# Conditioning matmuls laid in four 32-column strips, and the turning of their sums moved behind the next step, in a hybrid decoder layer

## Chip, cores and metric

One NeuronCore of a Trainium2 chip runs the whole kernel. The metric is the device time of one execution in microseconds; the kernel before takes 1827.87 us, the median of three runs (1827.17 to 1829.53).

## What is computed

One layer of a hybrid decoder over 1024 prompt tokens and 8 sample tokens (T = 1032, D = 1024), in fp32. The change touches the conditioning alone: from 9 vectors c (one for the prompt, eight for the samples) six vectors of 1024 are made for each by a product with `w_ada` (1024 x 6144), and these shift, scale and gate the two sub-layers.

```python
def adaln(c, w_ada, b_ada):
    m = jnp.einsum('nd,de->ne', jax.nn.silu(c), w_ada) + b_ada
    return tuple(jnp.split(m[:, None, :], 6, axis=-1))
...
shift1, scale1, gate1, shift2, scale2, gate2 = ada
h = rms_norm(x, g_pre_mix) * (1.0 + scale1) + shift1
q, kv_c, kv_s, kv_w, g_nsa, u, g_merge = project_in(h, w_in)
```

The first stage needs shift1 and scale1 (2048 of the 6144 columns) before it can make h; the other four vectors are needed later.

## The kernel before

The program is written by hand as a row of blocks, each with one instruction list per engine and a barrier at its end. The change is in the first two.

**First stage (lines 282 to 488).** SyncE's queue loads c, the small vectors and `w_ada` in eight slices of 256 columns (1 MB each) into a ring of four buffers `wa`; slice c from the fifth on is asked for when step c - 4 has ended on TensorE (`ada_done`, line 326). Behind them on the same queue stand the first weights of the next stage's GEMM (`in_load`). ScalarE's queue loads x, and ScalarE squares it for the norm. TensorE transposes c and then makes eight steps of conditioning (`condition`, line 415): a step is 8 fp32 matmuls, one for each 128 rows of D, with the 9 columns of `cT` as stationary and a slice of 256 columns of `wa` as moving operand, all added up in one PSUM tile `adaP` of 9 x 256; there are two such tiles in turn. VectorE, when it has scaled x by its norm (lines 455 and 456), copies each sum to a row of `arow` (line 459), and when all eight are there TensorE turns them by 16 small transposes (line 422) into `tp[0]`, 9 columns for each 128 outputs. VectorE adds the bias and makes `ada` and `sc1`. Then follow 16 pieces of h: TensorE transposes x, VectorE scales and shifts it into a ring of four `htmp` (line 477), ScalarE rounds it to `h_hi` (line 351), and GpSimd (even pieces, line 392) or VectorE (odd ones, line 469) takes the rest, `h_lo`. ScalarE and GpSimd cut the first GEMM weights in two the same way (`in_hi`, line 168, and `in_lo`, line 172), and these stand on their queues ahead of the pieces of h. A piece e from the fifth on waits until the rest of piece e - 4 is taken.

**Second stage (lines 520 to 681).** A GEMM of 15 units of 128 columns of `w_in` (72 matmuls of 344 tokens each, line 202): every operand is cut into a part `hi` and a rest `lo` that fit the fast fp32r form, and three products make the result. Between the units stand the remaining 16 steps of conditioning, one behind each unit and the last behind the fifteenth. Here `w_ada` is cut in two as well: ScalarE rounds a slice into `wa_hi` (line 570), GpSimd subtracts it into `wa_lo` (line 575), and a step is 16 fp32r matmuls (lines 551 and 552): `c_st` holds the 9 columns of c twice, rounded and rest, so that one matmul with `wa_hi` gives 18 rows, and a second with `wa_lo` adds to the first 9. VectorE copies the 18 x 256 sum to `arow_rest` (line 640), and TensorE adds the two halves and turns them at once (`turn_ada`, line 562) by a matmul with `fold`, the sum of two blocks of the identity. The order on TensorE is GEMM unit u, turning of step u - 1, step u; at the end turning 14, step 15, turning 15. `wa_rest` has two buffers, and slice c is asked for when step c - 2 has ended; `wa_hi` has one, so the cut of slice c waits for step c - 1.

Of the kernel before, what the change touches and what calls it, by code (L numbers as in the profile page):

```python
# [21 lines left out]
P = 128  # L22
# [3 lines left out]
NS = 8  # L26
# [217 lines left out]
def hybrid_step(nc, x_prompt, x_sample, cache_cmp_kv, cache_sel_kv, state_win_kv, state_pool, page_table,  # L244
# [3 lines left out]
    with ExitStack() as root:  # L248
# [35 lines left out]
        with ExitStack() as st:  # L284
# [6 lines left out]
            arow = at("arow", [1 + NS, 2 * D])  # L291
# [7 lines left out]
            adaP = [psum(st, f"adaP{i}", [1 + NS, AC]) for i in range(2)]  # L299
# [13 lines left out]
            with nc.Block() as block:  # L313
# [43 lines left out]
                def _(pool):  # L357
# [4 lines left out]
                    for m in (causal, behind, cmask, dmask):  # L362
                        pool.memset(m[:], 0.0)
# [35 lines left out]
                def _(pe):  # L399
# [38 lines left out]
                def _(dve):  # L438
# [21 lines left out]
                    dve.wait_ge(adaT_done, 1)  # L460
# [59 lines left out]
        with ExitStack() as st:  # L520
# [7 lines left out]
            NC2 = 2 * (1 + NS)  # L528
            c_st = at("c_st", [P, KD, NC2], F32R)
            fold = at("fold", [NC2, 1 + NS])  # L530
            assert at.at[0] <= buf.CONSTS + 5 * buf.SLAB
            wa_lo = buf.slabs(2, wa_at)("wa_rest_lo", [P, 2, KD, AC], F32R)
            wa_hi = buf.slabs(5, 3 * 8192)("wa_rest_hi", [P, KD, AC], F32R)
            behind_arow = buf.tail
            arow = buf.small("arow_rest", [NC2, 2, AC])
            buf.tail = behind_arow
            adaP = psum(st, "ada_rest", [NC2, AC])
# [3 lines left out]
            wahi_ready, walo_ready, chi_ready, cst_ready = (sem(n) for n in ("wa_rest_hi_ready", "wa_rest_lo_ready", "c_hi_ready", "c_st_ready"))  # L541

            def condition(pe, c):

                pe.wait_ge(walo_ready, c + 1)
# [19 lines left out]
            def cut_ada_hi(act, c):  # L565

                act.wait_ge(wa_loaded[c % 2], 16 * (c // 2 + 1))
                if c:
                    act.wait_ge(ada_done, c)
                act.activation(wa_hi[:], wa[:, c % 2], ACT.Copy).then_inc(wahi_ready, 1)  # L570

            def cut_ada_lo(pool, c):

                pool.wait_ge(wahi_ready, c + 1)
                pool.tensor_tensor(wa_lo[:, c % 2], wa[:, c % 2], wa_hi[:].bitcast(F32), ALU.subtract).then_inc(walo_ready, 1)

            with nc.Block() as block:
# [2573 lines left out]
```

## Time and profile before

| | |
|---|---|
| median of three runs | 1827.87 us (1827.17 to 1829.53) |
| span of the profiled execution | 1832.0 us, 28742 instructions |
| first stage, until the first GEMM record | 71.70 us |
| second stage, until the next stage's first record | 71.70 to 294.39 us |
| busy: TensorE, VectorE, ScalarE, GpSimd | 1687.3, 1113.9, 689.5, 539.9 us |

The trace is one execution, taken with the profiler; its times are counted from its first instruction, and the span stands here for its own time, as no separate time of that execution is recorded. Matmul records overlap: each one includes the way of its last columns through the array, so the distance from start to start is what a matmul costs in a row of them, not its duration. The trace writes an fp32 matmul of the program as two records, and an fp32r matmul or a transpose as one.

### The profile page before, as it was taken

How to read it: one execution, taken by the hardware profiler on the slowest of the kernel's cores; microseconds unless marked ns; L12 is line 12 of the kernel's file. 1: busy time of each engine (PE TensorE's matmuls, PEld its weight loads, DVE VectorE, ACT ScalarE, POOL GpSimd, SP SyncE). 2: the span in 40 equal slices, each digit the busy share in tenths (PEclk: the TensorE clock that was granted, in tenths of full speed). 3: DMA queues.
4: the chain of work that ended last, by engine and by line, in shares of the span. 5: the costliest groups of instructions: out<-in, count | busy, mean ns of one | idle time of the engine just before them, and what ended most of it. 6: DMA issues, size and time to landing. Idle time of an engine off the chain costs nothing. (4 is left out here: it accounts for less than half of the span.)

```text
span 1832.0 us, 28742 instructions
## 1 busy us (share of the span) xinstructions
PE 1687.3 (92%) x11500; PEld 1559.9 (85%) x11500; DVE 1113.9 (61%) x1843; ACT 689.5 (38%) x1298; POOL 539.9 (29%) x326
## 2 busy tenths in 40 slices
PE   6899997899999999998999887999999899999986
PEld 2699995688878887776999887999999799999985
DVE  2412114635667887763435477777777888888755
ACT  3312213234455565652324343333333333343322
POOL 1554541100000000000234445322221666666621
PEclk9899997689999999998999897999999999999998
DMA  9244434411111010012640232254455654333331
GB/s 300 75 122 104 111 109 111 126 46 47 47 32 43 28 39 28 24 50 86 204 141 35 69 114 73 77 162 139 128 155 163 215 189 142 128 128 128 116 116 70
DMA packets 211818, 193.24 MB, mean 105 GB/s; under 512 B 47014, under 2 KB 179218, under 8 KB 211650
## 3 DMA queue, kind: packets, MB, share of 16 engines
q1 hardware_dynamic: 203971, 181.18, 32.5%
q10 hardware_dynamic: 7718, 10.29, 1.7%
q8 instruction: 88, 1.44, 0.3%
q14 instruction: 41, 0.33, 0.1%
HBM read 143.83 MB, written 49.92 MB: 106 GB/s over the span
## 5 line engine op out<-in xcount | busy, mean ns | idle before, releaser
L1257 PE MATMUL gate_ps<-h_hi,gate_w_cut 128*128 128x344 f32 x768 | 228.7, 346 | 7.3 <-ACT gate_sum L1380 5.1
L2397 POOL TENSOR_TENSOR s_w_lo<-s_w_raw,s_w_hi 128x512 fp32r<-128x512 f32 x84 | 122.6, 1466 | 310.6 <-DVE s_w_raw L2882 254.3
L2141 ACT ACTIVATE s_w_hi<-s_w_raw 128x512 fp32r<-128x512 f32 x196 | 115.0, 624 | 180.2 <-DVE s_w_raw L2882 108.1
L2671 PE MATMUL ff_acc<-fq_hi,s_w_hi 128*128 128x258 f32 x784 | 160.1, 286 | 13.9 <-DVE yq L3023 7.2
L2671 PE MATMUL ff_acc<-fq_hi,s_w_lo 128*128 128x258 f32 x784 | 159.0, 284 | 0.0
L2671 PE MATMUL ff_acc<-fq_lo,s_w_hi 128*128 128x258 f32 x784 | 158.8, 284 | 0.0
L1257 PEld LDWEIGHTS gate_ps<-h_hi,gate_w_cut 128*128 128x128 f32 x768 | 142.7, 195 | 14.4 <-ACT gate_sum L1380 7.7
L3023 DVE TENSOR_TENSOR yq<-yq,ff_acc 128x516 f32<-128x516 f32 x180 | 122.3, 685 | 40.3 <-PE ff_acc L2671 37.9
L1448 DVE TENSOR_TENSOR p_lo<-pT,p_hi 128x512 fp32r<-128x512 f32 (+1 forms) x148 | 101.4, 686 | 69.6 <-ACT p_hi L1364 69.1
L1353 ACT ACTIVATE prob<-scores,bias 128x640 f32<-128x640 f32 (+7 forms) x192 | 106.0, 558 | 99.3 <-DVE bias L1421 50.1
L1559 POOL MEMSET qz<- 128x576 f32 x1 | 0.6, 584 | 467.5 <-POOLq L130 467.5
L2671 PEld LDWEIGHTS ff_acc<-fq_hi,s_w_hi 128*128 128x128 f32 x784 | 122.3, 191 | 16.0 <-DVE s_w_lo L2890 8.5
L2403 POOL TENSOR_TENSOR fq_lo<-fq_raw,fq_hi 128x1032 fp32r<-128x1032 f32 x49 | 133.0, 2739 | 5.7 <-ACT fq_hi L2169 5.7
L2890 DVE TENSOR_TENSOR s_w_lo<-s_w_raw,s_w_hi 128x512 fp32r<-128x512 f32 x112 | 130.6, 1188 | 0.0
L2882 DVE TENSOR_TENSOR s_w_raw<-s_w_raw,s_w_raw 128x512 f32<-128x512 f32 x112 | 106.4, 950 | 38.1 <-DMA s_w_raw<-in_w_ff_dram 33.9
L1364 ACT ACTIVATE p_hi<-pT 128x512 fp32r<-128x512 f32 (+1 forms) x148 | 88.1, 595 | 99.6 <-PE pT L1307 98.4
L1257 PE MATMUL gate_ps<-h_lo,gate_w_cut 128*128 128x344 f32 x384 | 125.2, 326 | 0.0
L2671 PEld LDWEIGHTS ff_acc<-fq_lo,s_w_hi 128*128 128x128 f32 x784 | 122.4, 191 | 0.0
L2671 PEld LDWEIGHTS ff_acc<-fq_hi,s_w_lo 128*128 128x128 f32 x784 | 122.2, 191 | 0.0
L172 POOL TENSOR_TENSOR w_lo<-w_raw,w_hi 128x512 fp32r<-128x512 f32 (+1 forms) x31 | 56.4, 1822 | 208.8 <-ACT w_hi L168 142.6
L1307 PE MATMUL pT<-ident,prob 128*128 128x128 f32 (+1 forms) x592 | 91.8, 278 | 0.4 <-DVE prob L1441 0.4
L2671 PE MATMUL ff_acc<-S_lo,s_w_hi 128*128 128x258 f32 x448 | 90.7, 284 | 0.0
(405 smaller groups left out, 4454.7 us busy)
## 6 DMA issues: line engine op xcount, KB each, us to landing
s_w_raw<-in_w_ff_dram SPq DMA_DIRECT2D x120, 256.0 KB, 5.0
fq_raw<-f_pairs SPq DMA_DIRECT2D x49, 516.0 KB, 7.1
wa_rest<-in_w_ada_dram SPq DMA_DIRECT2D x16, 1024.0 KB, 5.4
f_pairs<-f_stage SPq DMA_DIRECT2D x14, 1032.0 KB, 4.6
f_pairs<-f_stage SPq DMA_DIRECT2D x14, 774.0 KB, 7.5
gate_spill<-gate_sum SPq DMA_DIRECT2D x48, 172.0 KB, 1.9
gates<-gate_spill SPq DMA_DIRECT2D x16, 516.0 KB, 4.9
wa<-in_w_ada_dram SPq DMA_DIRECT2D x8, 1024.0 KB, 9.7
```

What stands on the lines that cost most here:

```text
L1257: last = pe.matmul(gps[:, 0:CH], gw_cut[:, 1 - u % 2, a, k], h[:, k, c * CH:(c + 1) * CH], start=(k == 0 and n == 0), stop=(k == KD - 1 an ...
L1307: last = pe.transpose(pT[t % RING][0:m, g * P:(g + 1) * P], prob[:, g, c:c + m], ident[:])
L1353: last = act.activation(prob[:, k, to:to + m], ps[:, c0:c0 + m], ACT.Exp, bias=bias[:, par, k, which:which + 1], accum_out=total[:, par, k ...
L1364: act.activation(p_hi[0:m, t % RING], pT[t % RING][0:m, :], ACT.Copy).then_inc(phi_ready, 1)
L1448: dve.tensor_tensor(p_lo[0:m, t % RING], pT[t % RING][0:m, :], p_hi[0:m, t % RING].bitcast(F32), ALU.subtract)\
L2141: act.activation(w_hi[s][:], w_raw[s][:], ACT.Copy).then_inc(ws_hi, 1)
L2397: pool.tensor_tensor(w_lo[s][:], w_raw[s][:], w_hi[s][:].bitcast(F32), ALU.subtract).then_inc(ws_lo_pool, 1)
L2403: pool.tensor_tensor(fq_lo[g % 2][i][:], fq_raw[g % 2][i][:], fq_hi[g % 2][i][:].bitcast(F32), ALU.subtract)\
L2671: last = pe.matmul(to[:, c], a, x[:, c * HQ:(c + 1) * HQ], start=(first and k == 0 and n == 0), stop=(k == len(xs) - 1 and n == 2), skip_g ...
L2882: dve.tensor_tensor(w_raw[slot_of[b, name]][:], w_raw[slot_of[b, left]][:], w_raw[slot_of[b, right]][:], ALU.subtract)\
L2890: dve.tensor_tensor(w_lo[s][:], w_raw[s][:], w_hi[s][:].bitcast(F32), ALU.subtract).then_inc(ws_lo_dve, 1)
L3023: dve.tensor_tensor(y, y, x, ALU.add).then_inc(st_dve, 1)
```

## The change

In both stages the stationary operand is c padded with zeros to 32 columns (`c_pad`, `c_st`, now plain fp32), and the matmul for the k-th 128 rows of D writes output partitions 32 (k mod 4) to 32 (k mod 4) + 31. The sum tile becomes 128 x 256: four strips of 32 partitions, each holding the sum over two of the eight k. The turning is a matmul with `fold` (128 x 9), the sum of the four 32-column blocks of the identity, which adds the four strips and turns them in one go.

In the first stage the turning is no longer done once at the end but step by step, two matmuls for step c - 1 behind step c. In the second stage the cuts of `w_ada` on ScalarE and GpSimd are gone, the step reads the loaded slice directly, and it has 8 fp32 matmuls in place of 16 fp32r ones.

```diff
@@ first stage, TensorE
                         for k in range(KD):
-                            last = pe.matmul(adaP[c % 2][:], cT[:, k], wa[:, c % NR, k], start=(k == 0), stop=(k == KD - 1))
+                            z = k % STRIPS * STRIP
+                            last = pe.matmul(adaP[c % 2][z:z + STRIP], c_pad[:, k], wa[:, c % NR, k], start=(k < STRIPS),
+                                             stop=(k >= KD - STRIPS), skip_group_check=True)
                         last.then_inc(ada_done, 1)
+
+                    def turn_ada(c):
+
+                        pe.wait_ge(arow_ready, c + 1)
+                        for n in range(c * AC // P, (c + 1) * AC // P):
+                            last = pe.matmul(tp[0][:, n * 16:n * 16 + 1 + NS], arow[:, n * P:(n + 1) * P], fold[:], start=True, stop=True)
+                        last.then_inc(adaT_done, 1)
 
                     for c in range(NA):
                         condition(c)
-                    pe.wait_ge(arow_ready, NA)
-                    for n in range(2 * KD):
-                        last = pe.transpose(tp[0][:, n * 16:n * 16 + 1 + NS], arow[:, n * P:(n + 1) * P], ident[0:1 + NS, 0:1 + NS])
-                    last.then_inc(adaT_done, 1)
+                        if c:
+                            turn_ada(c - 1)
+                    turn_ada(NA - 1)
@@ first stage, VectorE
-                    dve.tensor_copy(cT[:], tp[0][:, 0:KD * 16].rearrange("p (k n) -> p k n", k=KD)[:, :, 0:1 + NS]).then_inc(cT_ready, 1)
+                    turned = tp[0][:, 0:KD * 16].rearrange("p (k n) -> p k n", k=KD)[:, :, 0:1 + NS]
+                    dve.tensor_copy(cT[:], turned)
+                    dve.tensor_copy(c_pad[:, :, 0:1 + NS], turned)
                     dve.wait_ge(consts_ready, 1)
+                    dve.tensor_reduce(fold[:], ident[:].rearrange("p (g c) -> p c g", g=STRIPS)[:, 0:1 + NS], AX.X, ALU.add)\
+                       .then_inc(cT_ready, 1)
@@ second stage, a step on TensorE
-                pe.wait_ge(walo_ready, c + 1)
+                pe.wait_ge(wa_loaded[c % 2], 16 * (c // 2 + 1))
...
                 for k in range(KD):
-                    pe.matmul(adaP[:], c_st[:, k], wa_hi[:, k], start=(k == 0), stop=False, skip_group_check=True)
-                    last = pe.matmul(adaP[0:1 + NS], c_st[:, k, 0:1 + NS], wa_lo[:, c % 2, k], start=False, stop=(k == KD - 1),
-                                     skip_group_check=True)
+                    z = k % STRIPS * STRIP
+                    last = pe.matmul(adaP[z:z + STRIP], c_st[:, k], wa[:, c % 2, k], start=(k < STRIPS),
+                                     stop=(k >= KD - STRIPS), skip_group_check=True)
@@ second stage, ScalarE and GpSimd
-                    act.activation(c_st[:, :, 0:1 + NS], cT[:], ACT.Copy).then_inc(chi_ready, 1)
-                    cut_ada_hi(act, 0)
-                    for u in range(NU):
-                        if u + 2 < NU:
-                            g.cut_hi(act, u // 2 + 1, u % 2)
-                        cut_ada_hi(act, u + 1)
+                    for u in range(NU - 2):
+                        g.cut_hi(act, u // 2 + 1, u % 2)
...
-                    cut_ada_lo(pool, 0)
-                    for u in range(NU):
-                        if u + 2 < NU:
-                            g.cut_lo(pool, u // 2 + 1, u % 2)
-                        cut_ada_lo(pool, u + 1)
+                    for u in range(NU - 2):
+                        g.cut_lo(pool, u // 2 + 1, u % 2)
```

The first place is TensorE's list in the first stage, from the transposes of c to the transposes of x. Before, all 64 matmuls of the conditioning stand ahead of the turning:

```order
L402 MATMUL tp<-ident,vrow 128x84
L405 MATMUL tp<-ident,crow 128x9 x8
L415 MATMUL adaP<-wa,cT 9x256 x64
L422 MATMUL tp<-ident,arow 128x9 x16
L430 MATMUL tp<-ident,xt 128x128 x64
```

In the change the list there reads:

```order
L406 MATMUL tp<-ident,vrow 128x84
L409 MATMUL tp<-ident,crow 128x9 x8
L420 MATMUL adaP<-wa,c_pad 32x256 x16
L428 MATMUL tp<-fold_78,arow 128x9 x2
L420 MATMUL adaP<-wa,c_pad 32x256 x8
L428 MATMUL tp<-fold_78,arow 128x9 x2
...
L420 MATMUL adaP<-wa,c_pad 32x256 x8
L428 MATMUL tp<-fold_78,arow 128x9 x4
L442 MATMUL tp<-ident,xt 128x128 x64
```

Two steps run first, and from then on the two turning matmuls of a step stand behind the step that follows it; each of these waits for VectorE's copy.

The second place is the end of the second stage on TensorE, from the last GEMM unit to the barrier. Before, with the step's eight pairs shortened to their first:

```order
L202 MATMUL in_acc<-h_hi,w_lo 128x344 x3
L562 MATMUL ada_turned<-fold,arow_rest 128x9 x2
L551 MATMUL ada_rest<-wa_rest_hi,c_st 18x256
L552 MATMUL ada_rest<-wa_rest_lo,c_st 9x256
...
L562 MATMUL ada_turned<-fold,arow_rest 128x9 x2
L551 MATMUL ada_rest<-wa_rest_hi,c_st 18x256
L552 MATMUL ada_rest<-wa_rest_lo,c_st 9x256
...
L562 MATMUL ada_turned<-fold,arow_rest 128x9 x2
```

In the change:

```order
L202 MATMUL in_acc<-h_hi,w_lo 128x344 x3
L577 MATMUL ada_turned<-fold,arow_rest 128x9 x2
L567 MATMUL ada_rest<-wa_rest,c_st 32x256 x8
L577 MATMUL ada_turned<-fold,arow_rest 128x9 x2
L567 MATMUL ada_rest<-wa_rest,c_st 32x256 x8
L577 MATMUL ada_turned<-fold,arow_rest 128x9 x2
```

The order of steps and turnings is the same; each step has 8 matmuls of the program in place of 16, and reads `wa_rest` itself.

## Rows read from the trace of the kernel before

**Rows 1.** The page's head and its busy time of TensorE.
```profile
span 1832.0 us, 28742 instructions
...
PE 1687.3 (92%) x11500; PEld 1559.9 (85%) x11500; DVE 1113.9 (61%) x1843; ACT 689.5 (38%) x1298; POOL 539.9 (29%) x326
```

**Rows 2.** Timeline of PE, first stage: start, length, what, and idle time before it.
```profile
18.05 9.53 PE L415 MATMUL adaP<-wa,cT 128*9 128x256 f32 x32 [7.46 <-DMA wa<-in_w_ada_dram]
28.86 20.88 PE L415 MATMUL adaP<-wa,cT 128*9 128x256 f32 x96 [1.28 <-DVE arow L459]
50.25 1.16 PE L422 MATMUL tp<-ident,arow 9*128 9x9 f32 x16 [0.51 <-DVE arow L459]
```

**Rows 3.** Timeline of DVE, first stage.
```profile
28.31 0.74 DVE L459 COPY arow<-adaP 9x256 f32<-9x256 f32 x2
32.51 0.41 DVE L459 COPY arow<-adaP 9x256 f32<-9x256 f32 x1 [3.47 <-PE adaP L415]
35.97 0.41 DVE L459 COPY arow<-adaP 9x256 f32<-9x256 f32 x1 [3.04 <-PE adaP L415]
...
52.11 2.37 DVE L477 TENSOR_SCALAR htmp<-tp,sc,ada 128x512 f32<-128x512 f32 x3
...
55.41 1.52 DVE L477 TENSOR_SCALAR htmp<-tp,sc,ada 128x512 f32<-128x512 f32 x2
```

**Rows 4.** Table of stretches, first stage; behind the counts: clock, DMA share, GB/s.
```profile
27.60:31.50 3.90, 2.64 (x13) 1.17 (x14) 1.45 (x4) 0.00 (x0) 0.00 (x0) 1.00 1.01 342
```

**Rows 5.** Timeline of PE, second stage, around the first two steps.
```profile
85.36 0.62 PE L202 MATMUL in_acc<-h_hi,w_lo 128*128 128x344 f32 x3
85.82 0.28 PE L551 MATMUL ada_rest<-wa_rest_hi,c_st 128*18 128x256 f32 x1
...
87.68 0.64 PE L202 MATMUL in_acc<-h_hi,w_hi 128*128 128x344 f32 x3
...
99.14 0.61 PE L562 MATMUL ada_turned<-fold,arow_rest 18*128 18x9 f32 x4
99.67 0.29 PE L551 MATMUL ada_rest<-wa_rest_hi,c_st 128*18 128x256 f32 x1
```

**Rows 6.** Timeline of all engines, end of the second stage.
```profile
282.07 1.91 ACT L570 ACTIVATE wa_rest_hi<-wa_rest 128x2048 fp32r<-128x2048 f32 x1 [11.94 <-PE ada_rest L552]
282.48 0.61 PE L562 MATMUL ada_turned<-fold,arow_rest 18*128 18x9 f32 x4 [0.51 <-DVE arow_rest L640]
...
284.06 4.49 POOL L575 TENSOR_TENSOR wa_rest_lo<-wa_rest,wa_rest_hi 128x2048 fp32r<-128x2048 f32 x1 [9.25 <-ACT wa_rest_hi L570]
288.61 0.40 PE L551 MATMUL ada_rest<-wa_rest_hi,c_st 128*18 128x256 f32 x1 [5.52 <-POOL wa_rest_lo L575]
...
291.79 0.42 PE L552 MATMUL ada_rest<-wa_rest_lo,c_st 128*9 128x256 f32 x1
```

**Rows 7.** Table of stretches, the last step; columns as in rows 4.
```profile
288.60:292.00 3.40, 3.39 (x16) 2.14 (x16) 0.00 (x0) 0.00 (x0) 0.00 (x0) 0.50 0.00 0
```

**Rows 8.** Timeline of SyncE's queue and PE, the loads of cache pages.
```profile
283.06 4.17 SPq L514 DMA_DIRECT2D ck<-in_cache_cmp_kv_dram  x4
...
301.49 1.11 PE L994 MATMUL sh_tp<-ident,ck 128*128 128x128 f32 x4
```

**Rows 9.** Timeline of SyncE's queue, first stage.
```profile
35.96 0.37 SPq L326 DMA_DIRECT2D wa<-in_w_ada_dram  x1
36.37 6.82 SPq L162 DMA_DIRECT2D w_raw<-in_w_in_dram  x4
```

**Rows 10.** Timeline of ACT and POOL, first stage.
```profile
44.41 1.06 ACT L168 ACTIVATE w_hi<-w_raw 128x1024 fp32r<-128x1024 f32 x1 [22.96 <-DMA w_raw<-in_w_in_dram]
45.55 4.66 POOL L172 TENSOR_TENSOR w_lo<-w_raw,w_hi 128x1024 fp32r<-128x1024 f32 x2 [39.91 <-ACT w_hi L168]
...
53.66 1.28 POOL L392 TENSOR_TENSOR h_lo<-htmp,h_hi 128x512 fp32r<-128x512 f32 x1 [3.46 <-ACT h_hi L351]
```

**Rows 11.** Groups by line, 0 to 300 us: busy, mean ns of one, idle time before.
```profile
L551 PEld LDWEIGHTS ada_rest<-wa_rest_hi,c_st 128*18 128x18 f32 x128 | 12.8, 100 | 9.4 <-POOL wa_rest_lo L575 5.6
```

More of the change, by code:

```diff
@@ L290, in hybrid_step @@
             htmp = at("htmp", [P, 4, 512])
-            arow = at("arow", [1 + NS, 2 * D])
+            STRIP = 32
+            STRIPS = P // STRIP
+            arow = at("arow", [P, 2 * D])
+            c_pad = at("c_pad", [P, KD, STRIP])
+            fold = at("fold0", [P, 1 + NS])
             sq = at("sq", [P, D])
@@ L298, in hybrid_step @@
             tp = [psum(st, f"tp{i}", [P, 512]) for i in range(3)]
-            adaP = [psum(st, f"adaP{i}", [1 + NS, AC]) for i in range(2)]
+            adaP = [psum(st, f"adaP{i}", [P, AC]) for i in range(2)]
             vec_loaded, c_loaded, xs_loaded = sem("vec_loaded"), sem("c_loaded"), sem("xs_loaded")
@@ L361, in _ @@
                     pool.memset(ones[:], 1.0)
-                    for m in (causal, behind, cmask, dmask):
+                    for m in (causal, behind, cmask, dmask, c_pad):
                         pool.memset(m[:], 0.0)
@@ L459, in _ @@
                         dve.tensor_copy(arow[:, c * AC:(c + 1) * AC], adaP[c % 2][:]).then_inc(arow_ready, 1)
-                    dve.wait_ge(adaT_done, 1)
+                    dve.wait_ge(adaT_done, NA)
                     chain.then_wait(dve.tensor_tensor(ada[:, 0:2 * KD], tp[0][:, 0:2 * KD * 16].rearrange("p (n c) -> p n c", c=16)[:, :, 0:1 + NS], vecs[:, 0:2 * KD].unsqueeze(2).broadcast_to([P, 2 * KD, 1 + NS]), ALU.add))
@@ L527, in hybrid_step @@
             wa = at("wa_rest", [P, 2, KD, AC])
-            NC2 = 2 * (1 + NS)
-            c_st = at("c_st", [P, KD, NC2], F32R)
-            fold = at("fold", [NC2, 1 + NS])
+            STRIP = 32
+            STRIPS = P // STRIP
+            c_st = at("c_st", [P, KD, STRIP])
+            fold = at("fold", [P, 1 + NS])
             assert at.at[0] <= buf.CONSTS + 5 * buf.SLAB
-            wa_lo = buf.slabs(2, wa_at)("wa_rest_lo", [P, 2, KD, AC], F32R)
-            wa_hi = buf.slabs(5, 3 * 8192)("wa_rest_hi", [P, KD, AC], F32R)
             behind_arow = buf.tail
-            arow = buf.small("arow_rest", [NC2, 2, AC])
+            arow = buf.small("arow_rest", [P, 2, AC])
             buf.tail = behind_arow
-            adaP = psum(st, "ada_rest", [NC2, AC])
+            adaP = psum(st, "ada_rest", [P, AC])
             adaT = psum(st, "ada_turned", [P, AC // P, 1 + NS])
@@ L540, in hybrid_step @@
             ada_done, arow_ready, adaT_done, ada_taken = (sem(n) for n in ("ada_rest_done", "arow_rest_ready", "ada_rest_turned", "ada_rest_taken"))
-            wahi_ready, walo_ready, chi_ready, cst_ready = (sem(n) for n in ("wa_rest_hi_ready", "wa_rest_lo_ready", "c_hi_ready", "c_st_ready"))
+            cst_ready = sem("c_st_ready")
             def condition(pe, c):
-                pe.wait_ge(walo_ready, c + 1)
+                pe.wait_ge(wa_loaded[c % 2], 16 * (c // 2 + 1))
                 if c:
@@ L563, in turn_ada @@
                 last.then_inc(adaT_done, 1)
[L565 to L575, printed above, removed]
             with nc.Block() as block:
@@ L648, in take_ada @@
                            .then_inc(ada_taken, 1)
-                    dve.wait_ge(chi_ready, 1)
-                    dve.tensor_tensor(c_st[:, :, 1 + NS:NC2], cT[:], c_st[:, :, 0:1 + NS].bitcast(F32), ALU.subtract)
-                    dve.tensor_tensor(fold[:], ident[0:NC2, 0:1 + NS], ident[0:NC2, 1 + NS:NC2], ALU.add).then_inc(cst_ready, 1)
+                    dve.memset(c_st[:, :, 1 + NS:STRIP], 0.0)
+                    dve.tensor_copy(c_st[:, :, 0:1 + NS], cT[:])
+                    dve.tensor_reduce(fold[:], ident[:].rearrange("p (g c) -> p c g", g=STRIPS)[:, 0:1 + NS], AX.X, ALU.add)\
+                       .then_inc(cst_ready, 1)
                     for u in range(NU):
```

## The prediction

> **What bounds the kernel now.** I read the head of the page first: a span of 1832.0 us in which TensorE (PE) is busy 92% [rows 1]. So a microsecond taken off PE's queue is a microsecond off the end, unless another engine or a transfer is the next to be late. The two stages that the change touches lie one after the other at the start (0 to 71 us, 71 to 294 us), and everything behind them waits at barriers for them, so I add up what each gives back.
>
> First stage: PE starts the conditioning when the first slice of the weights lands (18.05) and then works almost without a break until the transposes of x begin; 32 records take it to 27.58 and 96 more run from 28.86 to 49.74 [rows 2]. The copies that VectorE (DVE) makes behind each step are 3.45 us apart (32.51, 35.97) [rows 3], so a step of 16 records at full speed costs 3.45 us, 216 ns a record. The weights' transfers fill the DMA engines up to 31.5 us (share 1.01) [rows 4]; from there on PE is the bound, as the later slices are asked for only when PE has freed a buffer.
>
> Second stage: 15 units of GEMM, each followed by a step of conditioning of 16 matmuls in 1.86 us (85.82 to 87.68), and from the second unit on a turning of 0.53 us (99.14 to 99.67) [rows 5]. PE has no idle time inside. At the end the sixteenth step waits for ScalarE and GpSimd to cut its weights: PE ends its turning at about 283.0, idles 5.52 us until 288.61 and ends the step at about 292.0 [rows 6]. In that step the granted clock is 0.50, the level of 1.2 GHz, right behind that idle time [rows 7].
>
> **What decides.** Each step is now 8 fp32 matmuls of 32 stationary columns, each into its own quarter of the output partitions. The trace writes an fp32 matmul of the program as two records, so this is the 16 records of the first stage again. Nothing in the trace shows what two matmuls in different strips do beside each other. One end is the row itself: the strips take turns, 3.45 us a step [rows 3]. The other end is all four side by side, a quarter of that, 0.87 us; the turning of before, 16 small matmuls with their loads in 1.16 us [rows 2], says that records and loads can be started every 70 ns or so, hence I take 1.0 us for this end. Below 0.87 nothing can go, since each strip still does four records of 216 ns.
>
> Between them I choose **two at a time**. The two records of one matmul follow each other and need the same strip, so the second waits a full 216 ns for the first. If records start in the order of the program, as all rows here do, the next strip's first record can run only beside this second one. Then the records of neighbouring strips overlap in pairs: nine slots of 216 ns, 1.95 us a step.
>
> The Trainium skill ("TensorE: Matmul & The Clock Gate", Part 3) has matmuls start and end strictly in program order, also across tiles, which is this mechanism; the trace agrees as far as it goes, with all records of PE in program order and no two tiles to compare. The same part gives 2.38 times for three column tiles, which no run here shows; with the same share for four tiles that would be an estimate of 3.2 times, a step of 1.1 us and a total of 1801 us, were each matmul one record.
>
> **The change part by part, with steps of 1.95 us.**
>
> *Loop of the second stage.* 15 steps of 1.95 in place of 1.86: +1.4 us. The ends are 15 x (1.0 - 1.86) = -12.9 and 15 x (3.45 - 1.86) = +23.9. The turning keeps its four records and 128 stationary columns, only with 128 rows in place of 18: 0. The switch from the GEMM's shape to the narrow one costs nothing now: the last three records of the GEMM start at 85.36 and the narrow ones at 85.82, 0.15 for each of the three [rows 5]; I take 0 for the strips too. The Trainium skill ("TensorEngine Tiling (Array Packing)", Key Properties) says that a change of tiling mode drains TensorE; by the tail of a record (a narrow one lasts 0.28 at a pitch of 0.116, so 0.16) that would be an estimate of two drains a step, about +5 us over the loop. The rows do not show one in before, where the shape changes as often.
>
> *Cuts that go.* ScalarE loses 16 cuts of weights and GpSimd 16 (1.91 and 4.49 us in the last unit) [rows 6]. A unit lasts 13.85 us (85.82 to 99.67) [rows 5], so inside the loop both end long before PE needs them, and this gives 0 there; nor does PE wait for the GEMM's own weights, whose cuts get freer queues.
>
> *Tail of the second stage.* The sixteenth step now needs only its weights (loaded a unit earlier) and the copy of step 14, so it follows the turning directly: 283.0 + 1.95 in place of 292.0 [rows 6], -7.05 us. Of this 5.5 is the wait for the cuts and the rest the step, which no longer starts at half clock. With 1.0 it is -8.0, with 3.45 it is -5.5. The loads of cache pages that start behind step 14 lose as much of their lead, which is 18.4 us today (issued from 283.06, used at 301.49) [rows 8]; they keep 11 us: 0.
>
> *First stage.* DVE first copies a sum when it has scaled x, at 28.31 [rows 3]. In both kernels the third step therefore can't start before 28.7, and the faster first two steps give nothing but an idle PE. From there: turning of step 0 (0.55, as in the second stage), step 2 until 31.3, turning, step 3 until 33.8. The eighth slice of the weights is asked for then, in place of 35.96, and the first GEMM's weights right behind (now 36.37) [rows 9]: 2.2 us earlier. If PE has fallen to half speed in its idle time, as at 288.61, a step costs twice as much, 3.9, and the eighth slice is asked for no earlier than now. What is late next is GpSimd: it cuts these GEMM weights until 45.55 + 4.66 = 50.2 [rows 10], 2.2 us earlier 48.0, and only then makes its first h_lo (1.28), which the fifth htmp waits for because the ring has four. That htmp started at 55.41 + 0.76 = 56.2 [rows 3]; it can now start at 48.0 + 1.3 = 49.3, or at 51.5 with PE at half speed. So the stage gives -6.9 to -4.7, and I take **-5.7**. The conditioning itself is ready before that. Today its last slice is there by 44.41, when the GEMM's weights, asked for behind it, are cut [rows 10], so by 42.2 with the shift; step, copy, turning and the 0.7 from turning to first htmp (51.41 to 52.11) [rows 2, 3] make 45.9, against the 48.0 of GpSimd. With four strips at a time the eighth slice is asked for at 31.5 to 33.3 and the stage gives about -8; in turns, a step costs 3.45 + 0.53 in place of 3.45, and two turnings of 0.53 stand at the end in place of a copy and 1.16 [rows 2]: +2.3.
>
> The first two steps run partly at half speed today, 0.30 us a record (9.53 for 32) [rows 2] against 0.216 later; they are covered by DVE. The zeroed padding, the second copy of c and the sum of the identity's blocks (three small instructions, under 1 us) lie before 18.05, while PE waits for the weights: 0 as long as that wait of 7.46 us lasts [rows 2].
>
> **Sum.** +1.4 - 7.05 - 5.7 = -11.3 us. The rows are from one execution of 1832.0 us span, 4.1 us above the median of the three timed runs (1827.87); the terms are differences, so I take them from the median: **1816.5 us**. With the bounds of this case alone (loop -1.8 to +2.9, for a step of 1.74, one slot fewer, to 2.05; first stage -6.9 to -4.7) it is 1812 to 1819.
>
> **Rivals.**
> *All four strips at a time.* For it: nothing in the program forbids it, and the strips share neither columns nor output partitions. Against it: the paired records. -12.9 - 8.0 - 8.0 = -28.9, so 1799; at the bare 0.87 us a step 1797.
>
> *Pairs, but each strip waits for its own weights.* If a strip's load is not pulled ahead over a waiting matmul, about 100 ns are added at each change of strip (a load of 18 columns lasts 100) [rows 11]: 317 ns a matmul, 2.54 us a step. Loop +10.2, tail -6.5, first stage about -4: 1827.5, no change.
>
> *The strips take turns.* The change then does not do what it says; one fp32 matmul at a time, 3.45 us a step, in place of the 1.86 that the cut weights cost. +23.9 - 5.5 + 2.3 = +20.7: 1849. It decides from about 320 ns a matmul, where the loop's loss eats the tail and the first stage. For it: every fp32 row of before has this pitch. Against it: there all matmuls use the same columns, so they could not show anything else.
>
> **Chances.** Two at a time 0.34, four at a time 0.30, strips that wait for weights 0.16, in turns 0.20. About 0.2%, 3.7 us, is what a measurement of this kernel can tell from no change. The first two cases are faster; of the third 0.04 is faster, 0.07 the same, 0.05 slower; the last is slower. Faster 0.68, same 0.07, slower 0.25. The range leaves out the case of turns (0.20) and runs from the bare quarter, 1797, to the upper side of the third case, 1832. Faster holds most of the chance; the likeliest case's own range is the 1812 to 1819 above.
>
> **What would show it.** In the changed profile: the distance from the first strip matmul to the next GEMM record in a unit (1.95 us; 1.0, 2.54 or 3.45 for the rivals); the sixteenth step right behind the turning, with the clock at 1.00; the eighth slice's issue near 33.8 us; GpSimd's first h_lo as what the fifth htmp waits for; the first GEMM record near 66 in place of 71.70. I am wrong if a step takes over 2.2 or under 1.7 us, if the GEMM's records behind the strips are stretched, or if the stage after the tail gives the gain back.

## The result, and the profile after

| | before | after |
|---|---|---|
| median | 1827.52 us (1825.80 to 1829.53, 4 runs) | 1804.52 us (1802.18 to 1805.52, 4 runs) |
| ratio, 95% interval | | 0.9871 [0.9856, 0.9886] |
| span of the profiled execution | 1832.0 us | 1803.7 us |
| first GEMM record | 71.70 us | 68.74 us |
| first step of the second stage | 85.82 us | 81.61 us |
| turning 14 | 282.48 us | 263.93 us |
| first record of the third stage | 294.39 us | 269.12 us |

The change makes the kernel 23.0 us faster, twice the 11.3 that were forecast. The spans of the two traces differ by 28.3. In every run some 1.8 us lie around the span, so the profiled execution of before took about 1833.8, 6.3 above its median, and the one of after (1805.52) lies 1.0 above its own; this is the 5.3 by which the traces differ more than the medians.

The page's head and its row of busy times, kernel after; they answer to [rows 1].

```profile
span 1803.7 us, 28730 instructions
...
PE 1656.8 (92%) x11516; PEld 1538.4 (85%) x11516; DVE 1116.3 (62%) x1846; ACT 658.2 (36%) x1281; POOL 467.9 (26%) x311
```

GpSimd (POOL) has lost 72 us of work and ScalarE (ACT) 31, the cuts that went; TensorE has lost 30.5, and it is still the engine that sets the pace.

Timeline of TensorE in the second stage of the kernel after, around the first two steps (start, length, what, count); they answer to [rows 5].

```profile
81.06 0.62 PE L202 MATMUL in_acc<-h_hi,w_lo 128*128 128x344 f32 x3
81.61 1.07 PE L567 MATMUL ada_rest<-wa_rest,c_st 128*32 128x256 f32 x16
82.61 0.75 PE L202 MATMUL in_acc<-h_hi,w_hi 128*128 128x344 f32 x3
...
94.09 0.51 PE L577 MATMUL ada_turned<-fold,arow_rest 128*128 128x9 f32 x4
94.53 1.07 PE L567 MATMUL ada_rest<-wa_rest,c_st 128*32 128x256 f32 x16
```

A step now takes 1.00 us from its first record to the next GEMM record (81.61 to 82.61), in place of 1.86, and a turning 0.44 from its first record to the step's (94.09 to 94.53) in place of 0.53. A unit has shrunk from 13.85 to 12.92. From the first step to turning 14 there are 15 steps and 14 turnings: 15 x 0.86 + 14 x 0.09 = 14.2 us, and the traces show 196.66 before and 182.32 after, 14.34 less.

The end of the second stage on TensorE and SyncE's queue (SPq), kernel after, up to the third stage's first record; it answers to [rows 6, 8].

```profile
263.93 0.61 PE L577 MATMUL ada_turned<-fold,arow_rest 128*128 128x9 f32 x4 [0.55 <-DVE arow_rest L637]
...
264.47 1.07 PE L567 MATMUL ada_rest<-wa_rest,c_st 128*32 128x256 f32 x16
264.50 4.17 SPq L530 DMA_DIRECT2D ck<-in_cache_cmp_kv_dram  x4
...
266.09 0.82 PE L577 MATMUL ada_turned<-fold,arow_rest 128*128 128x9 f32 x4 [0.55 <-DVE arow_rest L637]
...
269.12 0.59 PE L954 MATMUL sh_tp<-ident,cnewT 128*8 128x128 f32 x2 [2.21 <-PEq L581]
```

The sixteenth step follows turning 14 directly; the wait of 5.52 for GpSimd is gone. From turning 14 to the third stage it is 5.19 us in place of 11.91, 6.72 less. But TensorE now idles 2.21 at the barrier: SyncE is still busy issuing the four loads of cache pages, until 264.50 + 4.17 = 268.67, when all other engines are done.

Timeline of TensorE in the first stage, kernel after; it answers to [rows 2].

```profile
17.99 1.94 PE L420 MATMUL adaP<-wa,c_pad 128*32 128x256 f32 x16 [7.27 <-DMA wa<-in_w_ada_dram]
20.91 1.94 PE L420 MATMUL adaP<-wa,c_pad 128*32 128x256 f32 x16 [0.98 <-DMA wa<-in_w_ada_dram]
28.80 1.02 PE L428 MATMUL tp<-fold,arow 128*128 128x9 f32 x4 [5.95 <-DVE arow L475]
29.75 1.94 PE L420 MATMUL adaP<-wa,c_pad 128*32 128x256 f32 x16
31.62 1.02 PE L428 MATMUL tp<-fold,arow 128*128 128x9 f32 x4
...
43.85 1.94 PE L420 MATMUL adaP<-wa,c_pad 128*32 128x256 f32 x16
45.72 1.88 PE L428 MATMUL tp<-fold,arow 128*128 128x9 f32 x8
```

The same step that takes 1.00 us in the second stage takes 1.87 here (29.75 to 31.62), and a turning 0.95 in place of 0.44: TensorE runs at half speed through the whole conditioning, in one unbroken row from 28.80 to 47.6. (The column of the granted clock reads 1.00 there; the pitch of the records is what tells the speed.)

SyncE's queue in the first stage, kernel after; it answers to [rows 9].

```profile
31.75 3.19 SPq L330 DMA_DIRECT2D wa<-in_w_ada_dram  x2
34.98 6.97 SPq L162 DMA_DIRECT2D w_raw<-in_w_in_dram  x4
```

The weights of the first GEMM are asked for at 34.98, 1.39 earlier than before.

GpSimd and VectorE in the first stage, kernel after; the rows answer to [rows 3, 10].

```profile
44.30 4.67 POOL L172 TENSOR_TENSOR w_lo<-w_raw,w_hi 128x1024 fp32r<-128x1024 f32 x2 [38.42 <-ACT w_hi L168]
...
47.97 1.09 DVE L478 SCALAR_TENSOR_TENSOR sc<-ada,vecs 128x72 f32<-128x72 f32 x1
49.10 1.53 DVE L493 TENSOR_SCALAR htmp<-tp,sc,ada 128x512 f32<-128x512 f32 x2
```

The first htmp starts at 49.10, 3.01 earlier than the 52.11 of before, and from it to the first GEMM record it is 19.6 us in both kernels. So the 2.96 us that the first stage gives were gained before the first htmp, and nothing was gained or lost behind it. Right ahead of it stands `sc`, a tiny operation that took 0.23 before and 1.09 here; it ends (49.06) as GpSimd's cut ends (48.97).

Together: -2.96 - 14.34 - 6.72 = -24.0 us, against -23.0 between the medians. The first unit of the GEMM was a further 1.25 shorter in the trace of after (68.74 to 81.61 against 71.70 to 85.82). That is no work of the change: the GEMM starts at half speed in all traces, and TensorE reached full speed 6.1 us after its first record in before and 3.0 in after, while the traces of the eleven experiments below lie anywhere from 3.2 to 6.1. From the third stage's first record to the end the thirteen traces take 1530.1 to 1537.6 us, before the longest (after: 1534.6). So the sum of the rows can agree with the medians to a few us and no better.

### The profile page after: what moved, and what is told of

It is laid out like the page before. It is cut to its first block and busy times, and to the rows that moved or that the text cites. A ratio compares the mean times of both kernels' runs of the same rounds, so it can differ in the third digit from the quotient of the medians.

```text
span 1803.7 us, 28730 instructions
## 1 busy us (share of the span) xinstructions
PE 1656.8 (92%) x11516; PEld 1538.4 (85%) x11516; DVE 1116.3 (62%) x1846; ACT 658.2 (36%) x1281; POOL 467.9 (26%) x311
## 5 line engine op out<-in xcount | busy, mean ns | idle before, releaser
L2669 PEld LDWEIGHTS ff_acc<-fq_hi,s_w_hi 128*128 128x128 f32 x784 | 122.7, 191 | 14.3 <-DVE s_w_lo L2888 7.5
L168 ACT ACTIVATE w_hi<-w_raw 128x1024 fp32r<-128x1024 f32 (+1 forms) x23 | 20.9, 909 | 210.4 <-PE in_acc L202 155.6
```

What stands on the lines that cost most here:

```text
L2669: last = pe.matmul(to[:, c], a, x[:, c * HQ:(c + 1) * HQ], start=(first and k == 0 and n == 0), stop=(k == len(xs) - 1 and n == 2), skip_g ...
```

## The experiments

In the expectation of experiment 3 theory A is that each strip works off its own records, four strips beside each other, and B the prediction's, that records start in the order of the program; in that of experiment 4 A is the same, and B a fixed cost of a step. Each edit is shown against the changed kernel; `...` stands for lines left out. A ratio is to the kernel before on the same chip, with its 95% interval.

**1. Which stage gives how much.** The first keeps the first stage of before, the second keeps the second stage of before.

```diff
@@ e1: first stage as before
-                            last = pe.matmul(adaP[c % 2][z:z + STRIP], c_pad[:, k], wa[:, c % NR, k], start=(k < STRIPS),
...
+                            last = pe.matmul(adaP[c % 2][:], cT[:, k], wa[:, c % NR, k], start=(k == 0), stop=(k == KD - 1))
...
@@ e2: second stage as before
-                    last = pe.matmul(adaP[z:z + STRIP], c_st[:, k], wa[:, c % 2, k], start=(k < STRIPS),
...
+                    pe.matmul(adaP[:], c_st[:, k], wa_hi[:, k], start=(k == 0), stop=False, skip_group_check=True)
...
```

> The change in the second stage alone; the first stage is as before. Theory (four strips run side by side, a step 1.00 us): the loop gives 14.3 us and the tail 6.7, so 1807 to 1808, nine tenths of the gain. Rival (what the first stage moves changes the second as well, as its weights come earlier): under 18 us of gain, above 1810.

> The change in the first stage alone; the second stage is as before. Theory: its steps and turnings run at half speed, 1.88 and 0.95 us, so that TensorE stays the bound; the first GEMM record comes near 68.7 in place of 71.70 and the time is about 1824.5. Rival (the stage gives the 7 to 8 us that were counted for four strips at a time, and the profile of the change shows an unlucky execution): first record near 64, 1820.

Measured: the second stage alone 1807.37 us, ratio 0.9888 [0.9860, 0.9916], 21.3 us; the first stage alone 1824.97, ratio 0.9984 [0.9970, 0.9997], 3.7 us. They add up to 25.0, and the whole change gave 23.0; the intervals (15.4 to 25.6 us and 0.5 to 5.5) are too wide to rule out that the halves depend on each other by a few us, but no such dependence shows. The second stage gives most of the gain, and the first stage's gain is as small as its trace says (first GEMM record at 68.87).

**2. All matmuls in one strip.** The cuts stay away and the operand stays 32 columns wide, but every matmul of a step in the second stage writes partitions 0 to 31; the sum tile, its copy and `fold` shrink to 32 rows with it.

```diff
-                    z = k % STRIPS * STRIP
-                    last = pe.matmul(adaP[z:z + STRIP], c_st[:, k], wa[:, c % 2, k], start=(k < STRIPS),
-                                     stop=(k >= KD - STRIPS), skip_group_check=True)
+                    last = pe.matmul(adaP[:], c_st[:, k], wa[:, c % 2, k], start=(k == 0), stop=(k == KD - 1),
+                                     skip_group_check=True)
...
```

> As the change, but all 8 matmuls of a step in the second stage write the same 32 partitions. Theory (the gain is that of the strips): a step takes 16 records in turn, 3.45 us; against the change 15 x 2.45 + 2.45 = +39 us, so about 1844, slower than before. Rival (the gain is that of the cuts taken off ScalarE and GpSimd): the step lasts longer but the time stays under 1827.5.

Measured: 1844.24 us against 1828.69, 15.6 us slower than before, ratio 1.0088 [1.0059, 1.0117]. For the second stage this is the rival "in turns": its +23.9 and -5.5, with the -3.0 that the first stage measured, give +15.4. That the sum meets the 15.6 so closely is partly luck: by the trace the loop, from the first step to turning 14, grew by 26.7 (223.37 against 196.66) and the tail shrank by 5.5, and the rest of this trace ran 2.7 shorter than that of before. The gain is therefore not the cuts that went; without the strips the change loses. Timeline of TensorE in the first step of this kernel:

```profile
82.89 3.64 PE L566 MATMUL ada_rest<-wa_rest,c_st 128*32 128x256 f32 x16
86.46 0.74 PE L202 MATMUL in_acc<-h_hi,w_hi 128*128 128x344 f32 x3
```

**3. The strips in another order.** The same eight matmuls in the same four strips, but the two of a strip stand next to each other: 0 0 1 1 2 2 3 3 in place of 0 1 2 3 0 1 2 3. If records start in the order of the program, the four records of strip 0 now hold everybody up.

```diff
-                    z = k % STRIPS * STRIP
-                    last = pe.matmul(adaP[z:z + STRIP], c_st[:, k], wa[:, c % 2, k], start=(k < STRIPS),
-                                     stop=(k >= KD - STRIPS), skip_group_check=True)
+                    z = k // 2 * STRIP
+                    last = pe.matmul(adaP[z:z + STRIP], c_st[:, k], wa[:, c % 2, k], start=(k % 2 == 0),
+                                     stop=(k % 2 == 1), skip_group_check=True)
```

> As the change, but in the second stage neighbouring k share a strip: the strips of the 8 matmuls are 0 0 1 1 2 2 3 3 in place of 0 1 2 3 0 1 2 3. Theory A (each strip works off its own records, whatever stands between them in the program): a step stays at 1.00 to 1.1 us and the time at 1804 to 1806. Theory B (records start in the order of the program and one that waits for its strip holds up those behind it): four records in a row for a strip, thirteen slots of 216 ns, 2.8 us and more a step, about 1804.5 + 16 x 1.8 = 1833.

Measured: 1803.78 us, ratio 0.9871 [0.9843, 0.9898], as the change itself. Timeline of TensorE, first step of this kernel:

```profile
82.61 1.09 PE L567 MATMUL ada_rest<-wa_rest,c_st 128*32 128x256 f32 x16
83.63 0.59 PE L202 MATMUL in_acc<-h_hi,w_hi 128*128 128x344 f32 x2
```

The step is 1.02 us. B falls. A closer look at the first 0.09 us of the same step, in this kernel and then in the change (PE's timeline of a window of 0.12 us, with the records that are under way in it):

```profile
82.36 0.31 PE L202 MATMUL in_acc<-h_hi,w_lo 128*128 128x344 f32 x1
82.61 0.44 PE L567 MATMUL ada_rest<-wa_rest,c_st 128*32 128x256 f32 x4
```

```profile
81.37 0.31 PE L202 MATMUL in_acc<-h_hi,w_lo 128*128 128x344 f32 x1
81.61 0.42 PE L567 MATMUL ada_rest<-wa_rest,c_st 128*32 128x256 f32 x4
```

In both, four records are under way at once, behind the last one of the GEMM.

**4. Two strips.**

```diff
-                    z = k % STRIPS * STRIP
-                    last = pe.matmul(adaP[z:z + STRIP], c_st[:, k], wa[:, c % 2, k], start=(k < STRIPS),
-                                     stop=(k >= KD - STRIPS), skip_group_check=True)
+                    z = k % 2 * STRIP
+                    last = pe.matmul(adaP[z:z + STRIP], c_st[:, k], wa[:, c % 2, k], start=(k < 2),
+                                     stop=(k >= KD - 2), skip_group_check=True)
...
```

> As the change, but the second stage uses two strips, each with four of the eight matmuls. Theory A (each strip works off its own records, 216 ns each): eight rounds, 1.73 us, and the 0.13 that a step of four strips lasts beyond its four rounds, so 1.86 us a step, the same as the cut weights cost before; against the change 16 x 0.86 = +14 us, about 1818. Theory B (a fixed cost a step hides the number of strips): a step stays near 1.0 and the time near 1804.

Measured: 1820.43 us in one run, the kernel before 1828.25 on the same chip; the step takes 1.85 us, as theory A said. Timeline of TensorE, first step:

```profile
82.25 1.92 PE L567 MATMUL ada_rest<-wa_rest,c_st 128*32 128x256 f32 x16
84.10 0.74 PE L202 MATMUL in_acc<-h_hi,w_hi 128*128 128x344 f32 x3
```

The starts of the single records, read from the traces of these four kernels in ns from the step's first:

| strips | starts of the records | next GEMM record |
|---|---|---|
| one | 0, 240, then every 216 | 3571 |
| two | 0, 7; 240, 247; ... 1535, 1542 | 1851 |
| four, 0 1 2 3 0 1 2 3 | 0, 7, 13, 20; 240 to 260; 456 to 476; 672 to 692 | 1001 |
| four, 0 0 1 1 2 2 3 3 | 0, 13, 27, 40; 240 to 280; 457 to 496; 672 to 712 | 1021 |

A step is as many rounds as a strip has records (16, 8, 4), 240 ns the first and 216 each other one, and some 0.1 us at its end. In the last row the first four records of the program all belong to strip 0, and yet four records start within 40 ns: a strip's second record waits for its first, as the row of one strip shows, and the other strips don't wait with it.

**5. The turnings at the end.** In the first stage all steps first, then all turnings, as before the change.

```diff
                     for c in range(NA):
                         condition(c)
-                        if c:
-                            turn_ada(c - 1)
-                    turn_ada(NA - 1)
+                    for c in range(NA):
+                        turn_ada(c)
```

> As the change, but in the first stage all turnings stand behind the eighth step, as before the change. At half speed a step costs 1.88 and a turning 0.95 us in the profile of the change. Theory (TensorE at half speed is the bound): steps 2 to 7 follow each other or their transfers until about 41.5, then eight turnings at half speed take 7.6 us, so the turning ends near 49 in place of 47.6 and the first GEMM record comes near 70 in place of 68.7: moving the turnings is worth about 1.5 us. Rival (steps without turnings between them bring the speed up): the turnings take half, the first record comes at 66 to 67.

Measured: 1807.13 us in one run; the change on the same chip 1804.81 (1803.51 to 1806.01), so 2.3 later, with the first GEMM record at 70.10 in place of 68.74. Timeline of TensorE in its first stage, and below it the table of stretches (each stretch and its length; busy time of TensorE, its weight loads, VectorE, ScalarE and GpSimd; then granted clock, DMA share, GB/s):

```profile
29.09 5.40 PE L420 MATMUL adaP<-wa,c_pad 128*32 128x256 f32 x64 [6.04 <-DVE arow L474]
36.44 1.07 PE L420 MATMUL adaP<-wa,c_pad 128*32 128x256 f32 x16 [1.95 <-DMA wa<-in_w_ada_dram]
40.52 1.94 PE L420 MATMUL adaP<-wa,c_pad 128*32 128x256 f32 x16 [3.01 <-DMA wa<-in_w_ada_dram]
42.39 7.00 PE L428 MATMUL tp<-fold,arow 128*128 128x9 f32 x32
```

```profile
28.00:36.00 8.00, 5.40 (x64) 2.85 (x64) 2.97 (x7) 0.00 (x0) 0.00 (x0) 1.00 1.01 317
...
48.00:53.00 5.00, 4.87 (x23) 4.29 (x23) 2.66 (x5) 1.26 (x2) 1.32 (x2) 0.50 0.00 0
```

Four steps back to back take 5.40, so the speed did rise among them (the step at 36.44 takes 1.07). Then TensorE waits for weights, the clock falls to 0.50, and the last step and all 32 turning records run at half speed. Moving the turnings is worth about 1.4 us by the first GEMM record. The expectation's 70 came true, but not by its way: it had every step at half speed, and the steps that ran at full speed met the transfers instead.

**6. TensorE kept at work.** Eight extra matmuls, whose result nobody uses, stand where TensorE waits for VectorE's first copy.

```diff
                         condition(c)
+                        if c == 1:
+                            pe.wait_ge(wa_loaded[2], 16)
+                            for n in range(8):
+                                pe.matmul(tp[2][:, 0:AC], ident[:], wa[:, 2, n], start=True, stop=True)
```

> As the change, with 8 more fp32 matmuls of 128 columns in the first stage, between step 1 and the first turning, where TensorE idles; their results go nowhere. Theory (the stage gives 3 us in place of 8 because its steps and turnings run at half speed, behind an idle TensorE): if they bring the speed up, a step takes 1.0 and a turning 0.5 us, the eighth slice is asked for near 32 in place of 34.57 and the first GEMM record comes near 64: about 4 us under the change, 1800. Rival (the stage is held by the transfers and GpSimd, whatever TensorE's speed): first GEMM record between 68 and 69, time as the change.

Measured: 1805.83 us, ratio 0.9866 [0.9842, 0.9891], no different from the change. Timeline of TensorE in its first stage:

```profile
23.87 5.43 PE L436 MATMUL tp<-wa,ident 128*128 128x256 f32 x16 [1.08 <-DMA wa<-in_w_ada_dram]
...
29.57 1.07 PE L420 MATMUL adaP<-wa,c_pad 128*32 128x256 f32 x16
...
37.71 1.93 PE L420 MATMUL adaP<-wa,c_pad 128*32 128x256 f32 x16 [1.89 <-DMA wa<-in_w_ada_dram]
```

SyncE's queue in it:

```profile
32.66 8.64 SPq L162 DMA_DIRECT2D w_raw<-in_w_in_dram  x4
```

Four steps now run at full speed and the weights of the GEMM are asked for at 32.66 in place of 34.98. Then the transfers are the bound: step 6 waits 1.89 for its slice, and behind that wait TensorE is slow again. The first GEMM record comes at 66.20, 2.5 earlier, and the first unit of this execution was one of the long ones (14.0 us). So by this trace full speed from here on is worth 2.5 us before the transfers take over; the medians don't show it.

**7. The copies on ScalarE.** VectorE copies the sums only when it has scaled x, at 28.3; ScalarE is free then. Here it makes the copies of the first stage, and SyncE waits for the scaling of x before it loads the GEMM's weights.

```diff
@@ ScalarE
+                    for c in range(NA):
+                        act.wait_ge(ada_done, c + 1)
+                        act.activation(arow[:, c * AC:(c + 1) * AC], adaP[c % 2][:], ACT.Copy).then_inc(arow_ready, 1)
                     in_hi(act)
@@ VectorE
-                    for c in range(NA):
-                        dve.wait_ge(ada_done, c + 1)
-                        dve.tensor_copy(arow[:, c * AC:(c + 1) * AC], adaP[c % 2][:]).then_inc(arow_ready, 1)
@@ SyncE
+                    sp.wait_ge(x_scaled, 1)
                     in_load(sp)
```

> As the change, but in the first stage ScalarE copies the sums of the conditioning in place of VectorE, which is busy with the norm and with scaling x until 28.3; the loads of the GEMM's first weights wait for that scaling. Theory (from 22.9 to 28.8 the stage waits for VectorE's first copy alone): step 2 starts when its slice has landed, near 24, the transfers no longer pause, and the first GEMM record comes 3 to 5 us before that of the change, near 64.5: about 1800.5. Rival (behind the copies the transfers are the bound at once, and at half speed a step and a turning last as long as a slice's transfer, so nothing is won): first GEMM record within 1 us of 68.7.

Measured: 1800.89 us, ratio 0.9846 [0.9827, 0.9866]. TensorE, GpSimd and VectorE in its first stage:

```profile
23.96 1.94 PE L424 MATMUL adaP<-wa,c_pad 128*32 128x256 f32 x16
...
43.05 4.68 POOL L172 TENSOR_TENSOR w_lo<-w_raw,w_hi 128x1024 fp32r<-128x1024 f32 x2 [37.14 <-ACT w_hi L168]
...
43.75 1.74 DVE L479 SCALAR_TENSOR_TENSOR sc<-ada,vecs 128x72 f32<-128x72 f32 x1
45.53 1.53 DVE L494 TENSOR_SCALAR htmp<-tp,sc,ada 128x512 f32<-128x512 f32 x2
```

The third step starts at 23.96 in place of 29.75, the first htmp at 45.53 and the first GEMM record at 65.72, 3.0 earlier. The steps still take 1.87. And `sc` again takes long, 1.74, until 45.49, when the first of GpSimd's two cuts is done (45.39).

**8. Two cache pages in place of four.** Only the first page, two loads, is asked for ahead of the barrier; the other behind it.

```diff
                     sp.wait_ge(ada_done, NU)
-                    for n in range(2):
-                        load_compressed_pages(sp, n)
+                    load_compressed_pages(sp, 0)
...
+                    load_compressed_pages(sp, 1)
                     for n in range(2, NS):
```

> As the change, but the loads of the second sample's cache pages are issued by SyncE at the start of the third stage and no longer at the end of the second. Theory (the barrier behind the second stage waits for SyncE, which is still issuing these four loads): the idle time ahead of the third stage's first record falls from 2.21 to about 1.1 us and the stage begins 1.1 us sooner after the last turning. Rival (the barrier waits for something else): 2.2 us stay.

Measured: 1800.83 us in one run. Timeline of its tail, SyncE's queue and TensorE:

```profile
265.06 0.61 PE L577 MATMUL ada_turned<-fold,arow_rest 128*128 128x9 f32 x4 [0.55 <-DVE arow_rest L636]
...
265.63 1.94 SPq L530 DMA_DIRECT2D ck<-in_cache_cmp_kv_dram  x2
...
267.22 0.61 PE L577 MATMUL ada_turned<-fold,arow_rest 128*128 128x9 f32 x4 [0.55 <-DVE arow_rest L636]
...
268.91 0.59 PE L954 MATMUL sh_tp<-ident,cnewT 128*8 128x128 f32 x2 [1.08 <-PEq L581]
```

The idle time at the barrier falls from 2.21 to 1.08: the 1.1 us were SyncE's. From turning 14 to the third stage it is now 3.85 us (265.06 to 268.91), 8.06 less than the 11.91 of before. One run can't show 1.1 us in the total; the row shows it.

**9. Both of the last two together, and the change once more beside it.** The edits are those of 7 and 8; the second kernel is the change unaltered.

> Two of the edits together: ScalarE copies the sums of the first stage, and the second sample's pages are loaded at the start of the third stage. Theory (they act in different stages and add up): 3 us sooner at the first GEMM record and 1.1 us at the barrier behind the second stage, 4 us under the change. Rival (the third stage waits for the later pages): 3 us.

> The change itself, unaltered, beside the other two: 1803 to 1806, to compare with on the same chip.

Measured on one chip: both edits 1799.11 us (1796.99 to 1802.92), ratio 0.9853 [0.9828, 0.9877]; the change 1804.81, ratio 0.9886 [0.9866, 0.9905]. The version with both edits is 5.7 us under the change (each of its four runs is below all four of the change, 1803.51 to 1806.01) and 27 under the kernel before. The two traces show 2.9 of the 5.7 at the first GEMM record (65.64 against 68.56) and 1.3 from turning 14 to the third stage (3.85 against 5.17); the other 1.5 lie within the scatter of these runs.

## Why the prediction was wrong

**Steps of the second stage: wrong, and this is the miss.** The step that failed is "two at a time": "If records start in the order of the program, as all rows here do, the next strip's first record can run only beside this second one." All rows of before had one place in the array, where order and waiting for the place can't be told apart. Experiment 3 tells them apart: a strip's second record holds up its own strip only. What happened is the rival "four at a time", 1.00 us a step as it said, from four rounds of 216 ns. The term was +1.4 us and measured -14.3, of which about 13 are the steps and the rest the turnings; the rival had -12.9. These 15.7 us are more than the whole miss of 11.7 (23.0 measured, 11.3 forecast), as the first stage gave less than its term. The wide range, 1797 to 1832, does hold the 1804.5, but only because it was drawn around this rival too; the likeliest case's own 1812 to 1819 does not. Nor was the rival's total right part by part: its 1799 had -8.0 for the tail and -8.0 for the first stage, which gave 6.72 and 2.96.

The Trainium skill ("TensorE: Matmul & The Clock Gate", Part 3) has matmuls start and end strictly in program order across tiles; experiment 3 differs, with four starts within 40 ns where the program's first four records belong to one strip. The Trainium skill ("TensorEngine Tiling (Array Packing)", Key Properties) says that tiles work independently, and the table of starts agrees with that. I gave weight to the first sentence and left out the second.

**Drain at the switch of shape: taken as 0, about 0.2 us a step.** Behind the last round of a step 1001 - 888 = 113 ns pass until the GEMM's next record, and that record's own distance to the one behind it is 0.26 us in place of the 0.16 of before: together 0.2 a step, some 3 us in the 15 steps, so the first GEMM record behind a strip is stretched and only those after it keep their pitch. At the first step, where no turning stands between, the last GEMM record also starts 0.24 us ahead of the strip (81.37 and 81.61, experiment 3) in place of 0.16. My reason for 0 looked only at the narrow step of before, which shows no such gap at either end, and missed a row beside it. Timeline of TensorE, kernel before, ahead of the first turning:

```profile
98.58 0.62 PE L202 MATMUL in_acc<-h_hi,w_lo 128*128 128x344 f32 x3
99.14 0.61 PE L562 MATMUL ada_turned<-fold,arow_rest 18*128 18x9 f32 x4
```

The turning of 18 rows begins 0.56 us behind the GEMM's last three records, 0.09 more than three pitches. The change's turning has 128 rows and follows without that gap (93.62 and 94.09). So a cost of this kind was there in before, at another place, and the change gives that one back. The 0.09 by which a turning itself got shorter, 0.53 to 0.44, is another term that I took as 0: of its four records the second starts 27 ns behind the first in place of 132. The Trainium skill ("TensorEngine Tiling (Array Packing)", Key Properties) says that a change of tiling mode drains TensorE; the gaps at the strips and at the 18-row turning agree with it, and the estimate of +5 us that the prediction made from it and set aside stands beside these 3. The 18-column step of before shows no gap, and no run says why.

**Tail: right in kind, and its size by luck.** -6.72 against -7.05 looks close, but two errors cancel: with the step of 1.0 that was measured the same working gives -8.0, and 1.3 of that did not come. The wait for the cuts went and the step starts at full speed, as forecast. What was missed is "they keep 11 us: 0" on the page loads. I asked when the pages are needed, not how long SyncE issues them: 4.17 us, all of it ahead of a barrier, for which TensorE is ready 2.4 after the first of these loads (264.50 and 266.91). Experiment 8 returns the 1.1 at the barrier, and its tail, -8.06, is what that working gives.

**First stage: right in sign, half the size.** -2.96 against -5.7 and a lower end of -4.7. Two readings failed. The first is the speed: I allowed for half speed after the idle time, but summed with full speed; all eight steps and their turnings ran at half, and the last turning ended at 47.6 where the working had the first htmp at 45.9. Experiment 6 shows that full speed asks for the weights 2.3 us earlier and then meets the transfers. The second is what is late next. I named GpSimd's first `h_lo` and the fifth htmp; the rows show the first htmp, behind `sc`. In the ten traces in which `sc` starts while GpSimd cuts the GEMM's weights, it takes 1.03 to 1.74 us and ends less than 0.1 us behind the end of a cut (49.06 and 48.97 in the change). In the three in which GpSimd is done by then (before, the second stage alone of experiment 1, and experiment 5) it takes 0.23. VectorE, kernel before:

```profile
51.78 0.23 DVE L462 SCALAR_TENSOR_TENSOR sc<-ada,vecs 128x72 f32<-128x72 f32 x1
```

So GpSimd's cut was in the way, as I had it, but through VectorE and by some 0.86 us (1.09 - 0.23). The Trainium skill ("SBUF — State Buffer", SBUF: two separate sides) says that VectorE and GpSimd share a pair of ports, which one of them holds for a whole instruction; these rows agree. No experiment was made on it: that `sc` lasts as long as the cut is read from the rows, and that the ports are the reason is not shown.

**What stood.** The cuts hidden inside the loop were worth about 0 there, as the shorter steps and turnings alone make up 14.2 of the 14.3. The strips taken in turns would have lost (experiment 2): +26.7 in the loop where the last rival had +23.9, and -5.5 in the tail as it said.

**Open.** Why the first stage stays at half speed through 18 us of unbroken strips and turnings, while four steps without turnings (experiment 5) or eight wide matmuls (experiment 6) raise it, no run settles.

## What to carry to other kernels

Matmuls with few stationary columns can be laid side by side in column strips, and the time is that of the strip with the most records; the order in which the strips were written hardly mattered here (1.00 and 1.02 us). When a wait goes, ask at the next barrier for how long each queue is still issuing, not only when its data is needed. And cost a short stage at the engine's speed in that stage: the same step took 1.00 us in one place and 1.87 in another.

## What the runs showed that I had not expected

- An fp32 matmul in its own strip of 32 columns costs its strip two records of 216 ns for 256 columns and the other strips nothing: eight take 3.57, 1.85 and 1.00 us in one, two and four strips.
- A switch from the full array to a strip of 32 columns costs some 0.1 us and the one back some 0.2; one to a turning of 18 or 32 rows costs 0.1, and none was seen to a turning of 128 rows, nor at the 18-column step of before.
- The moment at which TensorE reaches full speed after the start of a GEMM scatters from 3.0 to 6.1 us over 13 traces with the same GEMM code, and the first unit's length with it from 12.9 to 14.1 us.
